# Normalising one token tile while the matrix engine finishes the other, at the stage boundaries of a transformer forward pass

**Profiler page.** The page is one execution under the profiler, slowest core; times in us unless marked ns, Lnnn a source line. Parts: engine busy times, 40 slices in busy tenths (PEclk is TensorE's granted clock), DMA queues, the critical chain, the costliest instruction groups (busy, mean ns, idle before and its releaser), DMA issues.

```text
span 2008.7 us, 26449 instructions
## 1 busy us (share of the span) xinstructions
PE 1907.4 (95%) x10021; PEld 1573.8 (78%) x10021; DVE 1400.4 (70%) x1165; ACT 1128.0 (56%) x988; POOL 63.7 (3%) x83
## 2 busy tenths in 40 slices
PE   7978999999999989798999999999999999999997
PEld 5856997796799867767878888787787877877875
DVE  4625775456455545547888889788788887888875
ACT  4524554364334433325776767677676776766762
POOL 2230000200000000000000000000000000000000
PEclk8988999999999999697999999999999999999999
DMA  7633555443355554025999999999999999999980
GB/s 249 168 103 105 177 197 174 136 152 110 120 191 185 175 181 147 1 64 205 356 353 329 348 333 359 337 332 342 330 361 340 335 360 327 353 343 323 357 306 33
DMA packets 251592, 486.95 MB, mean 242 GB/s; under 512 B 14108, under 2 KB 19292, under 8 KB 251536
## 3 DMA queue, kind: packets, MB, share of 16 engines
q1 hardware_dynamic: 244976, 477.30, 67.8%
q0 software_dynamic: 6560, 8.91, 1.5%
HBM read 484.05 MB, written 1.05 MB: 241 GB/s over the span
## 4 chain that ended last, share of the span: by engine, by line
PE 53%; DMA 15%; DVE 14%; ACT 7%; issue 6%; DVEq 2%; POOL 1%; POOLq 1%; SPq 0%; ACTq 0%
DMA w_raw<-in_moe_w_down 9%; DVE w_lo L932 8%; PE psum L2001 7%; PE psum L2003 7%; PE psum L2002 7%; ACT w_hi L528 6%; PE psum L1571 5%; DMA w_raw<-in_moe_w_gate_up 5%; PE psum L1573 5%; PE psum L1572 5%; PE psum L1605 3%; PE psum L1608 3%; PE psum L1607 3%; PE psum L1625 2%; DVE xt_lo L944 1%
## 5 line engine op out<-in xcount | busy, mean ns | idle before, releaser
L932 DVE TENSOR_TENSOR w_lo<-w_raw,w_hi 128x2048 fp32r<-128x2048 f32 (+1 forms) x475 | 1031.3, 2198 | 343.9 <-ACT w_hi L528 340.3
L528 ACT ACTIVATE w_hi<-w_raw 128x2048 fp32r<-128x2048 f32 (+1 forms) x475 | 862.5, 1838 | 286.7 <-DMA w_raw<-in_moe_w_gate_up 108.0
L2001 PE MATMUL psum<-w_hi,xg_hi 128*128 128x512 f32 x896 | 360.6, 402 | 1.2 <-DVE w_lo L932 0.6
L2002 PE MATMUL psum<-w_lo,xg_hi 128*128 128x512 f32 x896 | 355.0, 396 | 0.0
L2003 PE MATMUL psum<-w_hi,xg_lo 128*128 128x512 f32 x896 | 355.0, 396 | 0.0
L1605 PE MATMUL psum<-xt_hi,w_hi 128*128 128x256 f32 (+2 forms) x880 | 246.6, 280 | 2.4 <-DVE w_lo L932 2.0
L1607 PE MATMUL psum<-xt_lo,w_hi 128*128 128x256 f32 (+2 forms) x880 | 245.9, 279 | 0.0
L1608 PE MATMUL psum<-xt_hi,w_lo 128*128 128x256 f32 (+2 forms) x880 | 245.7, 279 | 0.0
L2003 PEld LDWEIGHTS psum<-w_hi,xg_lo 128*128 128x128 f32 x896 | 168.9, 188 | 41.0
L2001 PEld LDWEIGHTS psum<-w_hi,xg_hi 128*128 128x128 f32 x896 | 169.0, 189 | 40.1 <-DVE w_lo L932 1.4
L2002 PEld LDWEIGHTS psum<-w_lo,xg_hi 128*128 128x128 f32 x896 | 169.2, 189 | 38.1
(11 more groups left out here) (364 smaller groups left out, 1952.9 us busy)
## 6 DMA issues: line engine op xcount, KB each, us to landing
w_raw<-in_moe_w_gate_up SPq DMA_DIRECT2D x224, 1024.0 KB, 6.8
w_raw<-in_moe_w_down SPq DMA_DIRECT2D x96, 1024.0 KB, 7.0
w_raw<-in_w_up SPq DMA_DIRECT2D x22, 1024.0 KB, 5.7
w_raw<-in_ffn_w_gate_up SPq DMA_DIRECT2D x22, 1024.0 KB, 5.4
w_raw<-in_moe_w_down SPq DMA_DIRECT2D x32, 512.0 KB, 4.7
w_raw<-in_w_in SPq DMA_DIRECT2D x12, 1024.0 KB, 5.3
w_raw<-in_ab_w_in SPq DMA_DIRECT2D x12, 1024.0 KB, 5.2
w_raw<-in_w_down SPq DMA_DIRECT2D x10, 1024.0 KB, 6.9
```

The source lines that it names most:

```text
L528: return act.activation(o, i, func, **kw)
L932: TT(w_lo[:, k % RING, 0:n], w_raw[:, k % RING, 0:n], w_hi[:, k % RING, 0:n].bitcast(F32), ALU.subtract)\
L2001: mm(o, hi[:, q, :], wh, start=(q == first), stop=False)
L2002: mm(o, hi[:, q, :], wl, start=False, stop=False)
```

**Starting point.**

| what | value |
|---|---|
| median of 3 runs | 2015.74 us (2011.58 to 2018.71) |
| profiled execution | 2010.62 us, span 2008.7 us, granted TensorE clock 0.97 |
| TensorE busy | 1907.4 us (95%), filler products included |
| VectorE busy | 1400.4 us (70%) |
| ScalarE busy | 1128.0 us (56%) |
| chain that ended last | PE 53%, DMA 15%, DVE 14%, ACT 7%, issue 6% |

**Computes.**

```python
x = x + rmsnorm(mixer(h, w_in, ..., w_out), norm_mix_post)   # w_in, w_out
h = rmsnorm(x, norm_ffn_pre)
x = x + rmsnorm(conv_mlp(h, w_up, conv_ffn, w_down), norm_ffn_post)  # w_up, w_down
...
for i in range(2):
    h = fox_sb_mixer(x, ab_w_in, ..., ab_w_out) if i == 0 \
        else swa_mixer(x, c_w_qkv, ..., c_w_out)
    x = layer_norm(ALPHA * x + h, ln_mix_g[i], ln_mix_b[i])
    h = swiglu(x, ffn_w_gate_up, ffn_w_down) if i == 0 \
        else moe_swiglu(x, router_w, ...)                      # 8 experts, 2 per token
    x = layer_norm(ALPHA * x + h, ln_ffn_g[i], ln_ffn_b[i])
    x = x + sigmoid(x @ ple_w_gate[i]) * (p[i] @ ple_w_proj[i])
```

**Change tried.** For seven products (`w_in`, `w_out`, `w_down`, `ab_out`, `ffn_down`, `ple0`, `c_out`) the last two chunks are multiplied for tile 0 first and then for tile 1, and a semaphore tells when tile 0 is done. The product `w_in` had this before. The norm, root, turn and rounding are done per tile. The gain is multiplied in while the root is on its way, the root's table is asked for ahead of the squares, and the residual is added in one pass. In several places the remainder of the turned rows now comes before weight splits in VectorE's list. The fillers before and between the turns have new counts. In `ple0` the turns lie between the products of the projection and the gate. The norm after the experts stays as it was.

```diff
@@ TensorE
+            def last_rows(name, hi, lo, used=None, rc=0):
+                bl = phase[name][-1]
+                n_late = 2
+                wait_acc(bl[0], 0)
+                for i, (k0, _, _) in enumerate(bl[4]):
+                    if used:
+                        used(k0)
+                    if i < len(bl[4]) - n_late:
+                        rows_chunk(bl, i, hi, lo, rc)
+                late = range(len(bl[4]) - n_late, len(bl[4]))
+                for i in late:
+                    rows_chunk(bl, i, hi, lo, rc, tiles=(0,), mark="tile0_done" if i == late[-1] else None)
+                for i in late:
+                    rows_chunk(bl, i, hi, lo, rc, tiles=(1,))
-            BEFORE = (0, 10, 18, 24, 18, 28, 4, 14, 18, 28, 24)
+            BEFORE = (0, 10, 8, 0, 18, 0, 4, 0, 18, 0, 24)
+            BETWEEN = (0, 4, 14, 9, 4, 13, 4, 2, 4, 13, 4)
...
                     if t:
-                        keep_warm(4)
+                        keep_warm(BETWEEN[m])
...
-            project("w_out", xh, xl)
+            project_by_tile("w_out", xh, xl)
@@ ScalarE
+            def squares(name):
+                act.drain()
+                copy(stat[:, 12:13], stat[:, 12:13], ACT.Sqrt)
...
+                for t in range(NT):
+                    wait_tile(act, name, t)
+                    square(t, 1, b1)
+                    root_tile(t)
+                    yield t
...
-            squares("w_out")
-            root(1)
+            for t in squares("w_out"):
+                square_x(t, y, lambda t: act.wait_ge(S("x_tile"), t + 1))
+                root_tile(t)
+                if t == 0:
+                    for j in range(2):
+                        turned(2, j)
...
+                for t in squares("w_down"):
+                    if t == 0:
+                        turned(3, 0)
...
                 pace("ab_out")
-                root(4)
+                root_tile(0)
+                turned(5, 0)
+                root_tile(1)
@@ VectorE
+            def rms_after(i, name, done):
...
+                    def gained():
+                        k = TT(y[:, t, NB:D], acc[b1 % 2][t], g[:, NB:D], ALU.mult)
+                    rms_root(slice(t, t + 1), gained)
+                    STT(x[:, t, :], y[:, t, :], stat[:, 4 + t:5 + t], x[:, t, :], ALU.mult, ALU.add)
+                    dve.drain().then_inc(S(done), 1)
+                    yield t
...
+            def follow_norm(name, i, between=None):
...
+                for t in range(NT):
+                    wait_tile(dve, name, t)
+                    add_half(1, t, acc[b1 % 2][t])
+                    if t == NT - 1:
+                        dve.drain().then_inc(S(f"acc_free{b1 % 2}"), 1)
+                        if between:
+                            between()
+                    normalize(t, i, x)
+                dve.sem_inc(S("gain_used"), 2)
...
             if "ffn_down" in live:
-                follow_add("ffn_down")
-                layer_norm(5, 6)
+                follow_norm("ffn_down", 6, lambda: [turned(6, j) for j in range(2)])
@@ ple0, TensorE
+                products(blocks[0], 0, ph, pl, r4=r)
+                if i == 0:
+                    turn_tile(m, x, 0)
+                products(blocks[1], 0, ph, pl, r4=r)
...
+                    rows_chunk(blocks[2], 0, xh, xl, tiles=(0,), mark=None)
+                    turn_tile(m, x, 1)
+                    rows_chunk(blocks[2], 1, xh, xl, tiles=(0,), mark=None)
```

More of the change, by code:

```diff
@@ L9 @@
+import itertools
 from contextlib import ExitStack
@@ L318, in wait_evacuated, with wait_tile @@
             eng.wait_ge(S(f"acc_free{bb % 2}"), bb // 2 + 2 + r)
+        BY_TILE = ("w_in", "w_out", "w_down", "ab_out", "ffn_down", "ple0", "c_out")
+        def wait_tile(eng, name, t):
+            _, cc, _, _, ps = phase[name][-1]
+            if t == 0:
+                eng.wait_ge(S("tile0_done"), BY_TILE.index(name) + 1)
+            else:
+                wait_used(eng, cc + len(ps))
         def last_block(name):
@@ L539, in round_to, with root, root_tile @@
                     me.chunk += 1
-            def root(n):
-                act.wait_ge(S("ms_ready"), n + 1)
-                copy(stat[:, 2:4], stat[:, 0:2], ACT.Sqrt).then_inc(S("root_ready"), 1)
+            roots = itertools.count(1)
+            def root(tiles=slice(0, NT)):
+                act.wait_ge(S("ms_ready"), next(roots))
+                o = slice(2 + tiles.start, 2 + tiles.stop)
+                copy(stat[:, o], stat[:, tiles], ACT.Sqrt).then_inc(S("root_ready"), 1)
+            def root_tile(t):
+                root(slice(t, t + 1))
             def turned(m, j):
@@ L574, in log_sigmoid_tail, with square, square_x @@
                 return copy(o, o, ACT.Ln, bias=1.0)
+            def square(t, half, bb):
+                col = 8 + NT * half + t
+                copy(scr[:, 2, :], acc[bb % 2][t], ACT.Square, accum_out=stat[:, col:col + 1])
+                act.drain().then_inc(S("sq_ready"), 1)
             def squares(name):
[L578 to L586, removed]
-                for t in range(NT):
-                    ready(t)
-                    copy(junk[:, t, :], x[:, t, :], ACT.Square, accum_out=stat[:, 6 + t:7 + t])
-                    act.drain().then_inc(S("sq_ready"), 1)
+                act.drain()
+                copy(stat[:, 12:13], stat[:, 12:13], ACT.Sqrt)
+                (b0, c0, _, _, p0_), (b1, c1, _, _, p1_) = phase[name]
+                round_to(c0 + len(p0_) + 2)
+                wait_used(act, c0 + len(p0_))
+                for t in range(NT):
+                    square(t, 0, b0)
+                round_to(c1 + len(p1_) + 2)
+                for t in range(NT):
[3 more added lines that the diff above has]
+                    yield t
+            def square_x(t, out, ready):
+                ready(t)
+                copy(out[:, t, :], x[:, t, :], ACT.Square, accum_out=stat[:, 6 + t:7 + t])
+                act.drain().then_inc(S("sq_ready"), 1)
             def pace(name):
@@ L610, in _ @@
             copy(stat[:, 12:13], busy_first[:, 0:1], ACT.Sqrt)
-            squares_x(lambda t: act.wait_ge(S(f"x_landed{t}"), 16))
-            root(0)
+            for t in range(NT):
+                square_x(t, junk, lambda t: act.wait_ge(S(f"x_landed{t}"), 16))
+            root()
             round_to(1)
@@ L699, in _ @@
             if "w_up" in live:
-                squares_x(lambda t: act.wait_ge(S("x_tile"), t + 1))
-                root(2)
-                operand(2)
+                for j in range(2, 4):
+                    turned(2, j)
                 split_loop(act, "w_up", up_conv, me, unroll=True)
             if "w_down" in live:
-                squares("w_down")
-                root(3)
+                for t in squares("w_down"):
+                    if t == 0:
+                        turned(3, 0)
             def softmax(q, probs, smx_):
@@ L762, in _ @@
                 c_ab = chunk0["ab_in"]
-                operand(3)
+                for j in range(1, 4):
+                    turned(3, j)
                 round_to(c_ab + 4)
@@ L811, in _ @@
             if "ffn_up" in live:
-                operand(5)
+                for j in range(1, 4):
+                    turned(5, j)
                 round_p(0)
@@ L816, in _, with projected @@
                 pace("ffn_down")
-                root(5)
+                root_tile(0)
             def ple(i, m, r=0):
                 blocks = phase[f"ple{i}"]
-                round_to(blocks[0][1] + RING, r)
-                for bb, cc, n0, n, ps in blocks[0:2]:
+                (q0, c0, _, _, s0), (q1, c1, _, _, s1) = blocks[2:4]
+                def projected(bb, cc, n0, n, ps):
                     wait_used(act, cc + len(ps), r)
@@ L826, in ple, with gate @@
                     j.then_inc(S(f"acc_free{bb % 2}"), 1)
[L827 to L833, removed]
+                def gate(q, bb, t):
+                    j = copy(sig[:, q, t, :], acc[bb % 2][t], ACT.Sigmoid).then_inc(S("sig_ready"), 1)
+                if i:
+                    round_to(blocks[0][1] + RING, r)
+                    for block_ in blocks[0:2]:
+                        projected(*block_)
+                    operand(m)
+                else:
+                    turned(m, 0)
+                    turned(m, 1)
+                    root_tile(1)
+                    projected(*blocks[0])
+                    round_to(blocks[0][1] + 3, r)
+                    projected(*blocks[1])
+                    round_to(blocks[0][1] + 4, r)
+                    turned(m, 2)
+                    turned(m, 3)
+                round_to(c0 + len(s0) + 2, r)
+                wait_used(act, c0 + len(s0), r)
+                for t in range(NT):
+                    gate(0, q0, t)
+                act.drain().then_inc(S(f"acc_free{q0 % 2}"), 1)
+                round_to(c1 + len(s1) + 2, r)
+                for t in range(NT):
+                    if i == 0:
+                        wait_tile(act, "ple0", t)
```

(165 more changed lines are left out.)

17 lines of the change are left out of this document (10 added, 7 removed).

**Outcome.** The edit hardly moved the run time (-0.42%).

The changed kernel takes 2004.41 us (median, 1997.76 to 2017.68), against 2013.65 us for the kernel before, measured beside it: a ratio of 0.9958, with a 95% interval of 0.9942 to 0.9973. It is faster, but by about 9 us and not by 28.

What follows compares the result with a forecast made beforehand. Between stages one serial chain of ScalarE and VectorE was taken to set the time, with TensorE full otherwise. Gains of 32 us after six products, less 4 us, took 2015.7 to 1988 us, between 1978 and 2002.

Steps and rivals of the forecast that it cites:

- 28 were forecast: Whole kernel: 32 us of gains less 4 us, taking 2015.7 us to 1988.
- it was to shrink by 9.3: After ffn_down: 4.8 us as after ab_out plus 4.49 us of weight splits, 9.3 us off.
- the 4.49 us of weight splits that would no longer stand ahead of the remainders: After ffn_down: these splits leave the chain, 4.49 us off, since projection products fill the rest.
- The feared other side: TensorE's clock falls at six boundaries, about 6 us lost at each; about 2023 us; slower by over 0.3% 0.03.
- The 5.5 us off after `w_out`: Chain after w_out: 5.5 us off 19.0, with the 1.28 us table load in it.
- The 4.8 us off after `ab_out`: Chain after ab_out: 12.2 us shrink to about 7.4, 4.8 us off.
- the 4.8 us were met: After c_out, which has the same code as ab_out: as much off, 4.8 us.
- 4.3 for 4.5: After w_down, same squares, root and turn but one norm and not two: 4.5 us off.
- 3.2 for 3: After ple0, a short chain: 3 us off.
- The 4 us taken off for chunks waited for at the start of the next stage: Next stages' starts: chunks once split or loaded within the longer gaps are waited for, 4 us less gain.
- The gain reaches the end: Experts stream the same bytes and only start earlier, so all 28 us reach the end.
- a sum of 32: Gains after w_out, w_down, ab_out, c_out, ffn_down and ple0 together, 32 us, before the 4 us taken off.

**Why the prediction was wrong.**

**The outcome and its main cause.** The kernel gained 9 us (ratio 0.9958) where 28 were forecast. The mechanism was there: with the late products of both tiles put back together and all else of the change kept, the pauses after `w_out`, `w_down`, `ab_out`, `ple0` and `c_out` grew from 45.2 to 60.2 us in all, and the kernel took 2017 us, no faster than before. What made the gain small is what the change did at `ple0`: the stretch from `ffn_down`'s last product to `ple0`'s last grew from 41.3 to 44.1 us where it was to shrink by 9.3. With nothing changed but the places in ScalarE's and VectorE's lists where `ple0`'s first gate weights are rounded and split (ahead of tile 1's norm and turn; tile 1's root moved behind two copies of ScalarE), the stretch fell to 32.0 us and the kernel to 1988.39 us (ratio 0.9888). Another 8.8 us of the shortfall lie in four other places, told below.

**After `ffn_down`, the 4.49 us of weight splits that would no longer stand ahead of the remainders: the step that failed.** The forecast was 9.3 us off there, 4.8 by the overlap and 4.49 by the splits. It took an item that leaves its place in one engine's list for an item that leaves the path. TensorE needs a split gate chunk as much as it needs the turned rows. In the changed kernel ScalarE, waiting for tile 1's root, rounds the first gate chunk at 722.56 us, VectorE splits it only after tile 1's passes, and TensorE waits 4.7 us. Tile 1's turn stands behind those products in TensorE's list, so it comes at 732.19 although its rows were ready at 724.3. VectorE in turn holds the second split behind tile 1's remainders, and TensorE waits 3.8 us more. With the splits ahead the stretch did shrink by 9.3 us, from 41.3 to 32.0, but this equals the forecast in part by luck: 2.2 of them are a clock cost of the kernel before that the forecast did not count, so the waits alone gave about 7.1. Seen the same way, the change as it was gained nothing here: without the clock's cost the stretch is about 39.1 us in the kernel before (41.3 less 2.2) and 38.8 in the changed one (measured with filler products in its waits).

**The feared other side, that the clock falls at each boundary and takes the whole gain: it cost time at two boundaries, mostly at `ple0`.** In the two waits of TensorE there, 4.7 and 3.8 us, the granted clock fell to 0.50, the lower of the two levels (1.2 GHz), and the 12 gate products behind each took 5.5 us. With filler products in the two waits it stayed at 1.00, the 12 took 3.0 us and the stretch 38.8. So of the 12.1 us between 44.1 and 32.0, 5.3 are clock and 6.8 waits; and with the waits for split weights gone the low clock went too, with no fillers added. The kernel before also had one group at 0.50 there (its first 12 gate products took 5.2 us, 2.2 more than at 1.00), so the change raised this cost by about 3 us; the rest was there already. The Trainium skill (TensorE: Matmul & The Clock Gate, section "HAM oscillation — how this bites in real kernels") describes such a wait before each group of products, after which the group starts at half clock. The trace agrees at `ple0`: behind the waits of 4.7 and 3.8 us the products stood 0.43 us apart, at 0.50.

The second place is the pause after `w_out`. TensorE stood idle for 4.3 us ahead of tile 1's turn, the clock was at 0.50 from 171 to 175 us, and from the turn's start to the next product 4.4 us passed. In the kernel in which tile 1's squares came earlier it stood idle for 1.9 us, the clock was at 1.00, and these were 3.25 us. That is 1.1 us. In the pauses after `w_down`, `ab_out`, `ple0` and `c_out` the changed kernel's clock stayed at 1.00.

**The 5.5 us off after `w_out`: too much by 2.5.** The pause fell from 18.6 to 15.6 us. Tile 1's squares stood behind the rounding of tile 0's turned rows in ScalarE's list and began 4.45 us after the last product. With them ahead (and the table load moved, which acts elsewhere) the pause was 12.05 us; 2.4 of the 3.5 us are the order, 1.1 the clock.

**The 4.8 us off after `ab_out`: too much by 1.8.** It fell by 3.0. Two weight splits, 4.49 us, kept VectorE until 517.56 us while tile 0's sums waited. With one split ahead and not two the pause was 8.2 us, 4.5 less than before. After `c_out`, which has the same code but no splits there, the 4.8 us were met (4.65), as were `w_down` (4.3 for 4.5) and `ple0`'s end (3.2 for 3).

**The 4 us taken off for chunks waited for at the start of the next stage: placed wrongly.** The stages `w_up` and `ffn_up` kept their lengths. The waits for split gate chunks at `ple0`, 8.5 us, are a loss of just this kind, at one stage alone and twice the 4 us (they are in the account of `ple0` above). The other is 1.5 us in `w_down`: the request for the root's table, moved ahead of the squares, also came ahead of the stage's first weight rounding. With it behind the rounding the products took 63.4 us and not 64.9. The Trainium skill (ScalarE: Activation LUTs, section "What ACT_TABLE_LOAD costs") gives about 1283 ns for the load and 1380 ns for the drain with it, 2.66 us per switch. The load's 1.28 us agree; the rounding began 1.6 us later relative to the activation before it, and not 2.66, so here the measurement decides.

**"The gain reaches the end": not settled.** The experts took 4.7 us more in the changed kernel's profiled execution than before (1092.4 and 1087.7 us): TensorE waited 8.0 us for split weights in them and not 4.0, and the clock was at 0.50 from 1685 to 1692 us. Over all eight profiles this part took 1086 to 1102 us, in no order with its start, and the medians, 9.2 us apart, lie near the 10.5 us ahead of the experts.

**3.0 us of the profiled pair are of another kind.** The attention stage `ab_in`, untouched by the change, took 120.6 us against 117.6, with the clock at 0.50 near 470 us. Over all eight profiles this stretch took 117.6 us in four (the kernel before among them) and 120.6 to 130.1 us in the other four, with the same instructions. Whether the change makes the slow cases likelier is open; one profile of the kernel before is too little to say.

**What it adds up to.** The misses are 12.1 (`ple0`), 3.0 (clock in `ab_in`), 2.5 (`w_out`), 1.8 (`ab_out`) and 1.5 us (`w_down`), 20.9 of the 21.5 us between a sum of 32 and the 10.5 us that the profiled pair shows ahead of the experts. With all three repairs in one kernel (the places of `ple0`'s roundings and splits, one weight split and not two ahead of tile 0's norm, tile 1's squares ahead of tile 0's rounding and the table load behind the first weight rounding) the kernel took 1989.86 us in 4 runs, and the experts began 33 us earlier than before. That this is near the forecast 1988 is no sign that the forecast was sound: it needed other orders than the change had, and the repairs at `ple0` alone took 1988.39 us.

**What to carry to other kernels.**

To put work of one tile under the matrix engine's last products of another can be worth nearly its length (the overlap alone took 4.4 us off the pause after `c_out`, of a norm of 5 us), but only if nothing else stands in the helpers' lists where the early tile becomes ready: look at each engine's list for weight splits, roundings of the other tile, or table loads in between. An item moved behind another has left the path only if nobody waits for it; ask of each moved item what TensorE needs next. In an engine with an ordered list, look also for a product that waits ahead of a turn that is ready: tile 1's turn came 7.9 us after its rows here. No run moved that turn by itself.

**What the runs showed of the hardware.**

In the changed kernel a pause of TensorE of 4.7 us at `ple0` was followed by products at the lower clock, 0.43 us apart where 0.23 is normal (727.50 to 727.93). Filler products in that pause kept the clock at 1.00. In the pause after `w_out`, the five kernels in which TensorE stood idle for 3.5 to 4.3 us ahead of tile 1's turn had the clock at 0.50 during or just behind the turn, and took 3.6 to 4.4 us from the turn to the next product; the two that stood idle for 1.1 and 1.9 us had 1.00 and took 3.25. The clock can also fall with no long pause: in the changed kernel's `ab_in`, with products and scores alternating and TensorE counted busy in all of the time around, it fell to 0.50 near 470 us; a fall in this stretch shows in four of the eight profiled executions and not in the others, and the stretch, with the same instructions, took 117.6 to 130.1 us. That is more than some of the effects looked for here, so a difference between whole spans can hide them where single stretches show them.
